# Three weight sums of the up product, on GpSimd in place of VectorE

**Profile.** The page is one execution under the profiler, slowest core; times in us unless marked ns, Lnnn a source line. Parts: engine busy times, 40 slices in busy tenths (PEclk is TensorE's granted clock), DMA queues, the critical chain, the costliest instruction groups (busy, mean ns, idle before and its releaser), DMA issues.

```text
span 1432.5 us, 20928 instructions
## 1 busy us (share of the span) xinstructions
PE 1389.5 (97%) x8233; PEld 1255.6 (88%) x8233; DVE 808.4 (56%) x1337; ACT 509.8 (36%) x806; POOL 65.3 (5%) x112
## 2 busy tenths in 40 slices
PE   7999999989999998999999999999999999999997
PEld 7999988957677777999999999999999888888886
DVE  6315543257877656666766676676767522333355
ACT  6324444156567434323232222323333332212122
POOL 3000002112100000000000000000000000000000
PEclk9999999999999999999999999999999999999999
DMA  7122112226323321222121212212122712333135
GB/s 249 66 60 59 52 63 85 94 60 223 103 78 110 111 89 59 77 75 88 50 92 46 92 60 77 81 56 92 46 92 87 253 45 74 106 87 105 46 113 187
DMA packets 113384, 131.93 MB, mean 92 GB/s; under 512 B 5546, under 2 KB 93387, under 8 KB 113174
## 3 DMA queue, kind: packets, MB, share of 16 engines
q1 hardware_dynamic: 103736, 97.61, 21.6%
q0 software_dynamic: 9584, 33.41, 6.8%
HBM read 100.23 MB, written 30.77 MB: 91 GB/s over the span
## 4 chain that ended last, share of the span: by engine, by line
PE 91%; DVE 5%; ACT 2%; issue 1%; DMA 1%; SPq 0%; ACTq 0%; DVEq 0%
PE PS L2319 24%; PE PS L2416 21%; PE PS L2330 13%; PE PS L1966 10%; PE PS L2067 5%; PE PS L1955 5%; PE PS L2303 4%; PE PS L2142 2%; PE PS L2217 2%; PE PS L1990 2%; DVE x_all L1398 1%; PE PS L2073 1%; PE PS L2259 1%; PE PS L2165 1%; DMA raw<-in_w_up 0%
## 5 line engine op out<-in xcount | busy, mean ns | idle before, releaser
L2319 PE MATMUL PS<-x_all,up_hi 128*128 128x384 f32 x1344 | 261.3, 335 | 3.1 <-DVE val_ab L1778 2.1
L2319 PEld LDWEIGHTS PS<-x_all,up_hi 128*128 128x128 f32 x1344 | 236.3, 189 | 3.7 <-issue 2.4
L2319 PE MATMUL PS<-x_all,up_lo 128*128 128x384 f32 x672 | 144.1, 335 | 0.0
L2330 PE MATMUL PS<-x_all,up_hi 128*128 128x384 f32 x768 | 140.9, 334 | 0.3 <-DVE x_all L1398 0.3
L2330 PEld LDWEIGHTS PS<-x_all,up_hi 128*128 128x128 f32 x768 | 133.8, 188 | 0.6 <-DVE x_all L1398 0.6
L2319 PEld LDWEIGHTS PS<-x_all,up_lo 128*128 128x128 f32 x672 | 119.3, 188 | 0.0
L2416 PE MATMUL PS<-down_x 128*128 128x512 f32 x432 | 106.2, 390 | 0.0
L1398 DVE TENSOR_TENSOR up_lo<-raw,up_hi 128x512 fp32r<-128x512 f32 x96 | 78.8, 822 | 47.6 <-ACT up_hi L1246 41.6
L2416 PE MATMUL PS<-down_hi,down_x 128*128 128x512 f32 x288 | 96.5, 389 | 0.0
L1922 DVE TENSOR_TENSOR f_acc<-f_acc,PS 128x512 f32<-128x512 f32 x54 | 37.1, 686 | 105.1 <-PE PS L2416 105.1
L2416 PEld LDWEIGHTS PS<-down_x 128*128 128x128 f32 x432 | 80.8, 188 | 16.7
(11 more groups left out here) (386 smaller groups left out, 2477.8 us busy)
## 6 DMA issues: line engine op xcount, KB each, us to landing
raw<-in_w_up SPq DMA_DIRECT2D x48, 512.0 KB, 5.1
f_scratch<-f_out SPq DMA_DIRECT2D x24, 576.0 KB, 5.7
raw<-in_w_in SPq DMA_DIRECT2D x18, 512.0 KB, 4.4
down_x_raw<-f_scratch SPq DMA_DIRECT2D x24, 384.0 KB, 3.6
down_raw<-in_w_down SPq DMA_DIRECT2D x12, 512.0 KB, 4.8
down_x_raw<-in_w_down SPq DMA_DIRECT2D x12, 512.0 KB, 4.9
f_first_raw<-f_scratch SPq DMA_DIRECT2D x12, 384.0 KB, 3.7
x_in<-in_x_prompt SPq DMA_DIRECT2D x8, 512.0 KB, 5.1
```

The lines of the kernel that those rows point to most:

```text
L2319: last = pe.matmul(PS[:, BANK_OF[name], 0:HALF], (up_hi, up_lo)[wp][:, place, k * P:(k + 1) * P], x_all[:, :, x0:x0 + P], start=begins and ...
L2330: last = pe.matmul(PS[:, BANK_OF[name], 0:HALF], (up_hi, up_lo)[wp][:, places[k // KH], c0:c0 + P], x_all[:, :, x0:x0 + P], start=m == 0 a ...
```

**Timings so far.**

- three runs: 1435.61, 1436.72, 1437.67 us
- profiled execution: 1434.37 us, its span 1432.5 us
- PE busy: 1389.5 us (97%)
- DVE busy: 808.4 us (56%)
- ACT busy: 509.8 us (36%)
- POOL busy: 65.3 us (5%)
- mean granted TensorE clock: 0.993
- one turn of the up product (L1786 to L1786): 22.88 us

**Task.**

```python
h2 = rms_norm(x, norm_g[2])                       # 1152 x 1024
gate, val = jnp.split(h2 @ w_up, 2, axis=-1)      # w_up 1024 x 6144
gate_c, ffn_conv_new = causal_dwconv(gate, ffn_conv_h, ffn_conv_w, ffn_conv_b)
f = (jax.nn.gelu(gate_c) * val) @ w_down
x = x + rms_norm(f, norm_g[3])
```

**Modification.** VectorE's calls of `sums_123` inside the turns are dropped. GpSimd, which has no other work during the up product, gets a loop of its own with the same three operations, the same waits for the two halves of the weights, and one more wait (`product_done`) that keeps it from writing sums whose place is still read. VectorE keeps the sums of turn 0, the fourth sum (L1744) and all the low parts, and waits for `sums_ready` as before.

```diff
+        def sum_operands(parity):
+
+            a11 = raw[:, 0:1, 0:512]
+            a21, a22 = (raw[:, 1:2, q * 512:(q + 1) * 512] for q in range(2))
+            _, _, total = up_weights(8 * parity, 4)
+            return a11, a21, a22, total[:, 2:3, :], total[:, 1:2, :], total[:, 3:4, :]
...
@@ GpSimd, after the stores of x1
+            def sums_123(n, parity):
+
+                a11, a21, a22, s1, s2, s3 = sum_operands(parity)
+                for half in range(2):
+                    pool.wait_ge(raw_loaded[half], (n + (R_FFN // 2 + 1)) * 16)
+
+                pool.wait_ge(product_done, NP * n - (NP - 1))
+                pool.tensor_tensor(s1, a21, a22, ALU.add).then_inc(first_sum, 1)
+                pool.tensor_tensor(s3, a11, a21, ALU.subtract)
+                pool.wait_ge(first_sum, n + 1)
+                pool.tensor_tensor(s2, s1, a11, ALU.subtract).then_inc(sums_ready, 1)
+
+            sums_123(1, 1)
+            with pool.Fori(1, FT // 2) as g:
+                sums_123(g * 2, 0)
+                sums_123(g * 2 + 1, 1)
...
@@ VectorE, up_pair
                     first_combined(n, order)
-                sums_123(n + 1, 1 - parity)
                 value_of_second_tiles(n, order)
                 early_lo(n + 1, 1 - parity)
```

**Predicted.** TensorE was taken to bound the up product, with a second loop through VectorE nearly as long; GpSimd's sums would end 0.5 us too late in about 22 turns, adding 11 us to 1436.7 us: 1448 us, range 1437 to 1465.

**Outcome.** The edit cost 1.0% of the run time.

The changed kernel takes 1451.14 us (median of four runs, 1449.93 to 1452.28) against 1436.18 us for the kernel before (four runs): a ratio of 1.0102, 95% interval 1.0085 to 1.0120. It is slower by 15.0 us. The profiled execution took 1449.93 us and its span is 1448.1 us, 15.6 us more than before. The mean granted TensorE clock is 0.991, against 0.993; over 600 to 1100 us, within the turns of the up product, it is 1.00 in both.

What follows compares the result with a forecast made beforehand.

Steps and rivals of the forecast that it cites:

- TensorE sets the time before, so freed VectorE time is worth nothing: Up product, 560 to 1010 us: TensorE waits only 2.4 us in all, so VectorE's freed time can buy almost nothing.
- A sum on GpSimd takes an estimated 1.2 us: GpSimd's two-input sum in the up product: estimated 1.2 us, against VectorE's 0.69 us; at 1.0 us no loss.
- Three sums and the hand-overs end 3.86 us after the place where VectorE's sums began: Each up-product turn: VectorE's sums ran from 818.14 to 820.05; GpSimd's three with hand-overs would end near 822.0.
- 0.95 us come back, as VectorE's other operations run during the sums: VectorE reached the rounded sums at 822.53, though ready at 821.58; running its other operations meanwhile gives 0.95 us back.
- 0.5 us of spare time at the addition of P3: VectorE's wait for TensorE's P3 before L1786: 0.54 and 0.42 us in two turns, taken as 0.5 us spare.
- 0.5 us too late, times 22, is 11 us: Sums may end at about 821.5 but end near 822.0, 0.5 us late; about 22 turns make 11 us.

**Why the prediction held.**

The forecast was 1448 us in a range of 1437 to 1465; 1451.1 was measured, and the direction was given 78%. The main cause of the loss is that GpSimd takes twice as long for the sums, and that the sums lie on a loop with almost no spare time: load of the weights, three sums, rounding on ScalarE, low parts, convolution and gelu, late low parts, next load. GpSimd's three sums took 3.94 us a turn and VectorE's 1.90. Before, a turn took 22.88 us, as long as TensorE's work in it, and this loop waited 0.63 us of it for TensorE; after, it has no wait left, takes 23.43 us and sets the turn. From 600 to 1100 us the chain of work that ended last is TensorE's for 499.7 us before and for none after. With copies in place of the sums on GpSimd, 2.16 us in all, the kernel was back at 1434.15 us; with VectorE making the sums and one of them twice more, 3.35 us in all, it took 1459.31 us; the kernel before, measured beside these two, took 1435.38. So the length of this step sets the time, whoever makes it.

Step by step:

- *TensorE sets the time before, so freed VectorE time is worth nothing.* Right: VectorE's busy time fell from 808.4 to 767.0 us and bought nothing. With copies in place of the sums, VectorE is as free and the gain is at most 0.25% by the interval.
- *A sum on GpSimd takes an estimated 1.2 us.* Too low: 1.29 us alone. The estimate lay between VectorE's 0.69 us and 1.46 us, three passes at the rate of a memset. The first sum took 1.40 us on the mean, since in some turns it met a two-input operation of VectorE. The Trainium skill, "GPSIMD Engine Reference", section 3.1, has 4497 ns for 2,048 elements; scaled to 512 that gave an estimated 1.12 us. The trace has more, 1.29 us; scaling by columns leaves out a fixed part, and with copies in place of the sums a 16-column addition on GpSimd still took 0.22 us in a turn where nothing met it.
- *Three sums and the hand-overs end 3.86 us after the place where VectorE's sums began.* A little short: the three took 3.94 us, and GpSimd began 0.22 us after the landing of the load, where VectorE began after 0.09. The first sum's start is 0.13 us later, but the loads were 0.09 us shorter in this trace.
- *0.95 us come back, as VectorE's other operations run during the sums.* Nearly right: 0.86 us (from 2.49 to 1.64 us between the sums and their low parts). About 0.1 us from the end of the rounding to VectorE's start does not go away (831.74 to 831.86 in the timeline after).
- *0.5 us of spare time at the addition of P3.* Slightly low: 0.63 us a turn were used up. The mean over all turns, 0.62 us, was at hand and was the better figure; the 0.5 us was taken from two turns of the timeline.
- *0.5 us too late, times 22, is 11 us.* The turns measured 0.58 us and 12.4 us. The errors of the terms nearly cancel: the sums with their hand-over and the time given back were each put too favourably, the spare time too low. The mechanism was right; that the figure comes so near is in part luck.
- The other 2.9 of the 15.6 us between the two profiles were there before the first matmul of the up product (570.06 us before, 572.95 us after), where the change has no work. They go with TensorE's granted clock: up to that matmul it was at half, 1.2 GHz, for 13.7 us in all before and for 20.5 us after. In the traces of the four other kernels that matmul began at 567.05 to 567.84 us with 6.8 us at half, and at 569.71 us with 13.7 us. The last of them has all three sums on GpSimd too, so nothing shows that this part belongs to the change; in these two profiles the cost to set beside the forecast of 11 us is the 12.4 us of the turns.

Contention between the two engines was not in the prediction. It exists, but it isn't the main cause: with VectorE's subtraction moved out of the way every sum took 1.29 us, and the kernel still took 1450.58 us. With one sum on GpSimd beside VectorE's other two contention did cost time: that sum took 1.71 us, the three together 2.65, and the kernel 1439.64 us.

**What to carry to other kernels.**

Before work is moved to an idle engine, ask whether its result is waited for: an operation on the loop that reloads a buffer costs what it grows by, whoever runs it and however idle that engine is, less the spare time of the loop and less the wait that goes because the first engine is free earlier (here 2.04 us, less 0.63 and 0.86). The spare time is read where the busy engine waits for the bottleneck, here the 0.63 us at one addition; when that wait goes to zero the loop sets the time. A mean over all turns is a better measure of it than two turns, because loads vary (5.3 to 6.6 us in the kernel before).

**What the runs showed of the hardware.**

GpSimd needs 1.29 us for a two-input addition of 128x512 float32 (1.24 to 1.25 us from start to start where three follow one another) and 0.61 us for a copy of the same size where nothing met it; VectorE's addition takes 0.69 us (0.61 from start to start).

Operations of VectorE and GpSimd with two inputs in the on-chip memory (SBUF) held each other up in both directions. In the timeline of the changed kernel:

```profile
1060.67 1.28 POOL L988 TENSOR_TENSOR up_sum<-raw 128x512 f32<-128x512 f32 x1 [18.93 <-DMA raw<-in_w_up]
1060.81 1.69 DVE L1422 TENSOR_TENSOR up_lo<-raw,up_hi 128x512 fp32r<-128x512 f32 x1
1061.91 1.74 POOL L989 TENSOR_TENSOR up_sum<-raw 128x512 f32<-128x512 f32 x1
1063.61 1.29 POOL L991 TENSOR_TENSOR up_sum<-up_sum,raw 128x512 f32<-128x512 f32 x1
```

VectorE's subtraction, 0.69 us alone, began 0.14 us after GpSimd's sum and ended 0.55 us after it (1062.50 against 1061.95); GpSimd's next sum then stretched to 1.74 us. The waiting shows as a longer operation, not as idle time. The Trainium skill, "SBUF — State Buffer", section "SBUF: two separate sides", says that VectorE with two inputs in this memory and GpSimd share a port pair, which one of them holds for a whole instruction. This trace and the 1.71 us of the single sum beside VectorE agree with it to some 0.15 us: VectorE's subtraction ended 0.55 us after GpSimd's sum, where alone it takes 0.69 us.
